# Value products one tick later, ScalarE's recurrence phases ahead of its exponentials, and projections in even bundles

**Profiler page.** How to read it: one execution, slowest core, us unless ns; L and a number is a source line. 1 busy time by engine, 2 the same in 40 slices (tenths; PEclk the granted TensorE clock), 3 DMA queues, 4 the chain that set the end, 5 groups by cost and what they waited for, 6 DMA issues and landing times. The chain is left out here.

```text
span 1691.8 us, 33487 instructions; the slowest of 8 cores (1677.5 to 1691.8 us)
## 1 busy us (share of the span) xinstructions
PE 1447.8 (86%) x10549; PEld 797.6 (47%) x10549; DVE 953.1 (56%) x1821; ACT 938.8 (55%) x1609; POOL 334.7 (20%) x365
## 2 busy tenths in 40 slices
PE   5676778887898878888778796999999999998998
PEld 2333445454454545544445353544455555553443
DVE  3746663545434444445442474448888888883344
ACT  0243655666665666656677374356876666662111
POOL 1111211211212112111130100000054444440000
PEclk9878998999998999989977798999999999999999
DMA  8151211351314312122120665112333333322322
GB/s 135 26 94 26 38 34 32 57 85 30 51 27 79 66 29 48 30 47 52 26 51 2 162 155 120 26 26 84 142 57 57 57 57 57 57 45 81 113 104 108
DMA packets 29814, 108.79 MB, mean 64 GB/s; under 512 B 3432, under 2 KB 3944, under 8 KB 24400
## 3 DMA queue, kind: packets, MB, share of 16 engines
q0 software_dynamic: 19696, 69.72, 24.9%
q1 hardware_dynamic: 9952, 36.95, 6.1%
HBM read 159.60 MB, written 16.78 MB: 104 GB/s over the span
## 5 line engine op out<-in xcount | busy, mean ns | idle before, releaser
L804 ACT ACTIVATE sb_PT<-ps,sb_Bk 128x512 bf16<-128x512 f32 (+3 forms) x640 | 379.2, 661 | 271.0 <-PE ps L545 194.9
L1517 PE MATMUL ps<-at_XT,at_WU 128*128 128x413 bf16 (+1 forms) x1760 | 309.1, 338 | 0.9 <-DVE at_TA L1771 0.9
L1517 PEld LDWEIGHTS ps<-at_XT,at_WU 128*128 128x128 bf16 x1760 | 171.5, 98 | 137.4 <-issue 1.3
L572 PE MATMUL ps<-sb_V,sb_PT 128*128 128x65 bf16 x2368 | 145.2, 200 | 47.4 <-ACT sb_PT L804 32.4
L616 PE MATMUL ps<-sb_WA,at_xb 128*128 128x256 bf16 x1024 | 146.2, 305 | 29.7 <-DVE sb_A L1192 9.5
L1771 DVE SCALAR_TENSOR_TENSOR at_TG<-ps,sb_pp,at_TG 128x411 f32<-128x411 f32 (+1 forms) x220 | 140.9, 640 | 51.4 <-ACT at_TG L1655 51.4
L1418 POOL TENSOR_TENSOR at_H<-at_TG,at_TA 128x411 bf16<-128x411 f32 (+1 forms) x110 | 116.5, 1059 | 252.6 <-ACT at_TG L1663 252.5
L572 PEld LDWEIGHTS ps<-sb_V,sb_PT 128*128 128x128 bf16 x2368 | 112.5, 101 | 100.4 <-issue 82.1
L1449 PE MATMUL ps<-at_WD,at_H 128*128 128x512 bf16 x704 | 153.5, 381 | 4.7 <-POOL at_H L1418 4.7
L1771 DVE SCALAR_TENSOR_TENSOR at_TA<-ps,sb_pp,at_TA 128x411 f32<-128x411 f32 (+1 forms) x220 | 139.8, 636 | 5.3 <-ACT at_TA L1655 5.3
L616 PEld LDWEIGHTS ps<-sb_WA,at_xb 128*128 128x128 bf16 x1024 | 106.5, 108 | 67.0 <-issue 44.9
(11 more groups left out here) (226 smaller groups left out, 2154.1 us busy)
## 6 DMA issues: line engine op xcount, KB each, us to landing
at_xb<-xP POOLq DMA_DIRECT2D x32, 1024.0 KB, 9.5
at_WU<-wslab POOLq DMA_DIRECT2D x68, 256.0 KB, 4.8
at_xin<-xn SPq DMA_DIRECT2D x16, 512.0 KB, 3.8
x2s<-at_X SPq DMA_DIRECT2D x16, 512.0 KB, 2.7
at_xo_in<-x2s SPq DMA_DIRECT2D x16, 512.0 KB, 4.0
out<-at_xo SPq DMA_DIRECT2D x16, 512.0 KB, 2.9
at_WD<-w_down POOLq DMA_DIRECT2D x22, 256.0 KB, 4.2
sb_WB<-winB POOLq DMA_DIRECT2D x4, 1024.0 KB, 15.0
```

The costliest lines, as they stand in the source:

```text
L572: mm = e.matmul(ps[4 + x][:, 65 * q:65 * q + 65], PT[(2 * t + x) % NPT][:, 128 * q - off:128 * q - off + 128], V1[p % 2][:, kt, x, :], sta ...
L804: e.activation(out=PT[no % NPT][:, 0:512 - off], in_=ps[sring.of.get((t, x), 0)][:, 0:512 - off], func=AF.Exp, scale=0.125, bias=Bk[j][:, ...
L1517: mm = e.matmul(ps[k][:, 0:w], WU[n % 4][:, c, :], XT[:, c, 411 * j:411 * j + w], start=(c == 0), stop=(c == NCH - 1))
```

**Timings so far.**

- time, median of 3 runs: 1695.72 us
- the profiled execution, its own time: 1693.92 us
- its span on the slowest core: 1691.8 us
- busy PE, DVE, ACT, POOL: 86%, 56%, 55%, 20%
- chain that ended last: PE 39%, next DMA 2%
- busy PE from 500 to 700 us, granted clock: 166.67 us, 0.90
- busy PE from 1250 to 1700 us, granted clock: 429.07 us, 0.99

**Task.**

```python
# forgetting attention: 8 heads of 64, blocks of 128 queries; c = cumsum(log f)
logits = einsum('bhqd,bhkd->bhqk', q_blk, k) * scale + c_blk[..., :, None] - c[:, :, None, :]
p = softmax(where(causal, logits, -inf)); o = einsum('bhqk,bhkd->bhqd', p, v)
# HGRN2: 4 heads of 128 x 128, chunks of 64; cum = cumsum(log f) in the chunk
scores = einsum('bhtd,bhsd,bhtsd->bhts', qc, kc, exp(cum_t - cum_s))
o = einsum('bhts,bhsv->bhtv', scores, vc) + einsum('bhtd,bhdv->bhtv', qc * exp(cum), state)
state = exp(last)[..., None] * state + einsum('bhsd,bhsv->bhdv', kc * exp(last - cum), vc)
...
o = o * rsqrt(mean(o * o) + eps) * norm_g * silu(g)
```

**Change tried.** The bundles of n = 2 to 15 begin every 20 ticks and are 20 long (they were 20, 20, 16 and 24 long); those of n = 0 and 1 begin earlier. TensorE does the value products of step t - 1 in tick t, and not those of step t; VectorE's scaling and normalising of a block, and the transposes of its output, come one tick later with them. On ScalarE a tick's phases are issued ahead of its exponentials, and not behind them.

```diff
                 for n in range(16):
                     p, j = n // 4, n % 4
-                    begin = 80 * p + (-32, -12, 8, 24)[j] if n > 1 else (-28, -11)[n]
-                    length = (20, 20, 16, 24)[j] if n > 1 else (17, 17)[n]
+                    begin, length = (20 * n - 36, 20) if n > 1 else ((-32, 17), (-14, 18))[n]
...
-                    t = fill(FIRST[n] + n_steps(n) + 2, 1, "ot", n)
+                    t = fill(FIRST[n] + n_steps(n) + 3, 1, "ot", n)
...
                         if 0 <= t + 1 < len(STEPS):
                             pe_scores(e, t + 1)
                         go(e, phases, t)
-                        if 0 <= t < len(STEPS):
-                            pe_values(e, t)
+                        if 0 <= t - 1 < len(STEPS):
+                            pe_values(e, t - 1)
...
                     for t in TICKS:
+                        go(e, phases, t)
                         if 0 <= t < len(STEPS):
                             act_exps(e, t)
-                        go(e, phases, t)
...
                     for t in TICKS:
-                        if 0 < t <= len(STEPS):
-
-                            n, s = STEPS[t - 1]
+                        if 0 <= t - 2 < len(STEPS):
+
+                            n, s = STEPS[t - 2]
                             if s == n_steps(n) - 1:
                                 dve_norm(e, n)
```

**Outcome.** Slower: a run takes 1.8% more time than it did.

The changed kernel takes 1724.58 us (median of 3 runs, 1724.04 to 1725.23) where it took 1695.72: a ratio of 1.0177, 95% interval 1.0158 to 1.0195, so some 30 us slower.

What follows compares the result with a forecast made beforehand. It took the merged mixers, about 900 of 1692 us, as bound by TensorE and ScalarE waiting for each other in turn, neither full. Gains of 16, 7 and 7 us made 30, giving 1667 us, between 1632 and 1700.

Steps and rivals of the forecast that it cites:

- Phases in front of the exponentials hand their results to the fills of the next tick earlier: Merged mixers, ScalarE's order: phases issued first give the next tick's fills their inputs sooner; no size of its own.
- a quarter of the 29.7 us that TensorE stood before projections: Merged mixers: a quarter of TensorE's 29.7 us standing before one group of projections would go, 7 us.
- The other side named in the prediction: Mixers: phases behind needed fills delay ScalarE, four 0.66 us waits in 16 bundles, 42 us, 1738 us; over 2% slower 0.08.
- the 30 forecast: Merged mixers: estimated total gain, 16 us for exponentials, 7 before projections and 7 from fewer clock falls.
- half of the 32.4 us: Merged mixers: late values would save half of the 32.4 us that value products wait for an exponential, 16 us.
- fewer fills in the 16-tick stretches: Merged mixers: even bundles take fills out of the 16-tick stretches, which were the densest; no size given.
- Falls of the clock, four or five less: Merged mixers: four or five fewer falls of the clock at about 1.5 us each, 7 us gained.

**Why the prediction was wrong.**

I forecast 1667 us, a gain of 29; the kernel took 1724.58 in place of 1695.72, a ratio of 1.0177 (1.0158 to 1.0195).

**The main cause is ScalarE's order.** Phases ahead of the exponentials, undone alone, bring the changed kernel to 1706.44 us: 18 of the 29 us. Put alone into the old kernel they cost 51 us (ratio 1.0304). The step of the prediction that failed is "Phases in front of the exponentials hand their results to the fills of the next tick earlier", which gave this part a benefit and, in the sum, no price. The term that it can stand behind is a quarter of the 29.7 us that TensorE stood before projections (7 us); but the three largest of those waits, 21.1 us, ended with work of VectorE and not of ScalarE, and in the changed kernel they grew to 36.6 us in all (to 42.0 with the even bundles alone). What TensorE does wait for is the exponentials. TensorE's waits for exponentials rose from 49.4 to 90.3 us (mean of eight cores) when the phases went ahead of them beside the other two parts, and its idle time by 22.2 us, which covers the 21.2 us by which the mixers' stretch grew.

**How it costs.** The other side named in the prediction (phases that stand for inputs from the fill just before them, 42 us, 1738 us in all) had the right part and the wrong mechanism. With bundles and late values kept, five kinds of phases ahead, among them the turned keys before which ScalarE stands longest, cost nothing: 1706.97 us against 1706.44 with none ahead, though ScalarE stood 70.9 us longer before its phases, some 40 of them for fills and 34 for VectorE. With the tails' and the two other decay exponentials put back behind, the changed kernel took 1714.61 us, two thirds of the order's cost (by ratios 1.0177 to 1.0103, where 1.0066 has all phases behind). ScalarE stands before the tails nearly as long either way (30.7 us with all phases ahead, 25.9 with all behind); but ahead, the exponentials that TensorE needs stand with them, and TensorE's waits right behind the tails are 31.3 us and not 9.3. In one place ScalarE stands 4.00 us for VectorE with a pair of scores ready, and TensorE, out of work, stands 4.32. The remaining third was not taken apart; the traces point to the other phases, behind which TensorE waits 34 us for exponentials and not 5. This is the account of the changed kernel only. In the old kernel all phases ahead cost 51 us with waits behind the tails of just 13.5 us (7.0 before), and six kinds without the decay exponentials already cost some 20 us (ratio 1.0126); what carries the cost there is not shown.

**The other cause: two gains that do not add.** The prediction added its terms as if they were independent. Even bundles alone gave 0.9890 and late values alone 0.9927, together 31 us by product of the ratios, which is almost the 30 forecast; but the two together gave 1.0066, 11 us slower than before. Some 15 to 19 of these 42 us are a side effect in the plan of fills: the transposes of a block's output, asked for one tick later, push the recurrence's fills to other ticks, and with that request put back the pair took 1691.53 us, a ratio of 0.9952. Of the 13.9 us that the traces show of it, 5.0 are TensorE's idle time and 8.9 its busy time, with the clock longer at its lower level under the moved plan (212 us against 191). The rest, 23 to 27 us, stays open. Two things are seen there, beside the bundles alone: TensorE's waits for exponentials are 50.2 us and not 26.5, and the values wait longer for a block's normalising (23.7 against 12.2 us on the profiled cores); no run isolated either.

**Late values, "half of the 32.4 us"** that the values stood for exponentials. The size came out near (0.7% alone, 12 us, where 16 were meant), the mechanism did not: alone, TensorE's waits for exponentials grew from 48.3 to 58.5 us. Its idle time rose by 5.2 us, and its busy time (length less idle) fell from 674.9 to 657.7 us for the same instructions, so the gain lies in faster matmuls and not in shorter waits: TensorE's clock was at its lower level for 152 us of the stretch, where it had been for 168 (means of eight cores).

**Even bundles.** The reason given, fewer fills in the 16-tick stretches, was right in kind and took no term of its own: with the bundles alone the four blocks of 16 ticks took 167.3 us in place of 200.1, those of 24 ticks 257.2 in place of 234.8, and the others 19.8 us less (means of eight cores; some 10 us of the sum are the stretch's later start). They took TensorE's idle time from 156.6 to 141.6 us, the waits for exponentials from 48.3 to 26.5.

**Falls of the clock, four or five less, 7 us to be gained.** They became more: in the mixers' stretch the clock fell 41.5 times a core where it had fallen 31.4 times, and it was at its lower level for 193 us where it had been for 168 (means of eight cores). The window from 500 to 700 us, 0.90 before and after on the profiled cores, does not show this.

**What to carry to other kernels.**

On an engine that works in order, put ahead what another engine waits for, and behind it what only has to be done some time: here the exponentials that TensorE needs belong ahead of the recurrence's decay exponentials, which put back behind them gave back two thirds of the cost. A wait that appears in the profile is not yet a cost: look at what the engine that bounds the stretch waits for, and whether that sits behind the wait. Measure parts of a joint change alone and together, and where a planner places the work, compare the plans: a request one tick later moved other work, at a cost of some 15 to 19 us where 30 were to be gained.

**What the runs showed of the hardware.**

- Of the same matmuls, TensorE's busy time in the mixers ranged from 657.7 us (late values alone) to 704.9 us (phases ahead alone). At the 4.32 us pause above, 16 matmuls took 2.99 us behind it, at the lower level of the clock, and 1.91 elsewhere. Of the 53 us by which the stretch grew with the phases ahead alone, 23 are idle time and 30 busy time; TensorE's busy time at the lower level rose from 152 to 198 us, at the full one it fell from 522 to 505, so most of the 30 us is matmuls that ran at half the clock (means of eight cores). Which of its two levels the clock is at thus moved the time about as much as the waits themselves. The Trainium skill, page "TensorE: Matmul & The Clock Gate", section "A second HAM failure mode: psum-queue depth-cycling", tells of a kernel whose short pauses between groups of matmuls made the clock swing between its two levels. These runs agree: with the phases ahead alone, and 23 us more of pauses, the clock fell 42.9 times a core in the stretch, where it fell 31.4 times before. On single cores the granted clock from 500 to 700 us was 0.89 with bundles and late values, and 0.91 with bundles alone:

```profile
500.00:700.00 200.00, 159.67 (x1420) 95.15 (x1432) 94.45 (x193) 125.60 (x209) 40.02 (x37) 0.89 0.29 53
```

```profile
500.00:700.00 200.00, 170.07 (x1574) 98.46 (x1571) 93.77 (x198) 128.88 (x215) 36.27 (x37) 0.91 0.28 50
```

- In those two windows (bundles and late values first, bundles alone second) TensorE is busy 159.67 and 170.07 us: the slower kernel is idle longer and has the lower clock too.
- Beside bundles and late values ScalarE stood 70.9 us longer before its phases at no cost (1706.97 us against 1706.44); its idle time before exponentials, 237.7 us, fell by 65.6. In the old kernel 98.2 us more of such standing (147.2 against 49.0) came with a loss of 1.26%.
